# A two-block decoder in one launch: x in three column parts, first three weight pieces in quarters, tables between later pieces, operand halves from PSUM, own banks for unit 1

### What does this kernel compute?

```python
D_MODEL, SEQ, DEPTH, EPS = 1024, 256, 2, 1e-6

def rms_norm(x, g):
    y = x * lax.rsqrt(jnp.mean(x * x, axis=-1, keepdims=True) + EPS)
    return y * g

def first_block(x, ...):
    for l in range(DEPTH):
        h = rms_norm(x, norm1_g[l])
        proj = h @ w_in[l]                       # 1024 x 3584, seven units of 512 columns
        rq, rk, rv, rg, sq, sk, sv = jnp.split(proj, IN_SPLITS, axis=-1)
        ...                                      # retention and stick-breaking heads
        x = x + jnp.concatenate([ret, sb], axis=-1) @ w_out[l]
        h = rms_norm(x, norm2_g[l])
        x = x + (silu(h @ w_gate[l]) * (h @ w_up[l])) @ w_down[l]
    return rms_norm(x, final_g)
# second_block: the same frame with latent, dilated and neighbourhood attention
```

### Which lines change?

x comes in three column parts (256, 256, 512), each row tile by itself, with quarters of the weights between them, and piece 2 comes in quarters as well. SyncE issues the tables after pieces 4, 5 and 6, and the final gain after piece 7. Each k tile of the first operand has a half bank of its own in rotation over four banks; ScalarE writes its high half straight from PSUM with the gain, and VectorE its low half with one operation from the same PSUM. In both layers of block 1, unit 1 is summed in banks 4 and 5 (`ACC + 2`), so a unit of the first three waits for the banks of the unit two before it. ScalarE squares x after quarter 9.

```diff
...
-        x_loaded = ctx.enter_context(nc.semaphore("x_loaded"))
+        x_loaded = [ctx.enter_context(nc.semaphore(f"x_loaded_{i}")) for i in range(2)]
         consts_loaded = ctx.enter_context(nc.semaphore("consts_loaded"))
...
         warm_ready = ctx.enter_context(nc.semaphore("warm_ready"))
-        quarter_loaded = [ctx.enter_context(nc.semaphore(f"quarter_loaded_{i}")) for i in range(8)]
+        quarter_loaded = [ctx.enter_context(nc.semaphore(f"quarter_loaded_{i}")) for i in range(12)]
         quarter_high = ctx.enter_context(nc.semaphore("quarter_high"))
         quarter_split = ctx.enter_context(nc.semaphore("quarter_split"))
+        tile_t = ctx.enter_context(nc.semaphore("tile_t"))
+        tile_high = ctx.enter_context(nc.semaphore("tile_high"))
+        tile_low = ctx.enter_context(nc.semaphore("tile_low"))
         fin_ready = ctx.enter_context(nc.semaphore("fin_ready"))
         out_ready_act = ctx.enter_context(nc.semaphore("out_ready_act"))
         masks_loaded = ctx.enter_context(nc.semaphore("masks_loaded"))
...
             return buf[:, i // 4, (i % 4) * 512:(i % 4 + 1) * 512]
-        loads = [(rope_b, consts["rope_b"]), (rope_a, consts["rope_a"]),
-                 (rope_r, consts["rope_r"]), (d0, consts["decay0"]), (d1, consts["decay1"]),
-                 (neg_tri, consts["neg_tri"]), (neg_ones, consts["neg_ones"]), (col_mask[:, :], consts["col_mask"])]
+        loads = [(rope_r, consts["rope_r"]), (neg_tri, consts["neg_tri"]), (neg_ones, consts["neg_ones"]),
+                 (d0, consts["decay0"]), (d1, consts["decay1"]),
+                 (rope_b, consts["rope_b"]), (rope_a, consts["rope_a"]), (col_mask[:, :], consts["col_mask"])]
         def width(L, q):
...
                 return Layer(BLOCK_1, q // N1), q % N1
             return Layer(BLOCK_2, (q - DEPTH * N1) // N2), (q - DEPTH * N1) % N2
+        def tile_bank(k):
+            return bank((TR, TR + 1, ACC, ACC + 1)[k % 4])
         def used(L, q):
             return piece_used.by(L, q + 1)
...
             if L.block == BLOCK_2 and use < 9:
                 return bank((PROJ, ACC, ACC + 2)[use % 3] + t)
+            if L.block == BLOCK_1 and use == 1:
+                return bank(ACC + 2 + t)
             return bank(PROJ + t)
...
-            return proj_free[t].by(L, max(0, use - 2) if L.block == BLOCK_2 and use < 10 else use)
+            if L.block == BLOCK_2:
+                return proj_free[t].by(L, max(0, use - 2) if use < 10 else use)
+            return proj_free[t].by(L, max(0, use - 1) if use < 3 else use)
         def step_kind(m):
...
         @block.sync
         def _(sp):
-            for t in range(NT):
-                sp.dma_start(x[:, t, 0:512], x_in[t * P:(t + 1) * P, 0:512]).then_inc(x_loaded, 16)
-            for i in range(8):
-                sp.dma_start(quarter(raw, i), weights[i // 4][:, (i % 4) * 512:(i % 4 + 1) * 512])\
-                    .then_inc(quarter_loaded[i], 16)
-                if i == 1:
-                    for t in range(NT):
-                        sp.dma_start(x[:, t, 512:1024], x_in[t * P:(t + 1) * P, 512:1024])\
-                            .then_inc(x_rest_loaded, 16)
-            for s in range(2):
-                sp.sem_inc(raw_full[s].sem, 16)
-            sp.dma_start(raw[:, 2, :], weights[2]).then_inc(raw_full[2].sem, 16)
+            def x_columns(a, b, loaded):
+                for t in range(NT):
+                    sp.dma_start(x[:, t, a:b], x_in[t * P:(t + 1) * P, a:b]).then_inc(loaded, 16)
+            def quarters(*those):
+                for i in those:
+                    sp.dma_start(quarter(raw, i), weights[i // 4][:, (i % 4) * 512:(i % 4 + 1) * 512])\
+                        .then_inc(quarter_loaded[i], 16)
...
                 sp.wait_ge(split_ready.sem, q - RING + 1)
+                if q < 2 * RING:
+                    sp.sem_inc(raw_full[q % RING].sem, 16)
                 sp.dma_start(raw[:, q % RING, 0:n], weights[q][:, 0:n]).then_inc(raw_full[q % RING].sem, 16)
+            def tables(some):
+                for dst, src in some:
+                    sp.dma_start(dst, src).then_inc(consts_loaded, 16)
+            x_columns(0, 256, x_loaded[0])
+            quarters(0)
+            x_columns(256, 512, x_loaded[1])
+            quarters(1, 2)
+            x_columns(512, 1024, x_rest_loaded)
+            quarters(3, 4, 5, 6, 7, 8, 9, 10, 11)
             next_piece(RING)
             next_piece(RING + 1)
+            tables(loads[:3])
+            next_piece(RING + 2)
+            tables(loads[3:])
+            next_piece(RING + 3)
+            sp.dma_start(mask_stage, masks).then_inc(masks_loaded, 16)
             sp.dma_start(gain2[:, :, :], gains2).then_inc(gain2_loaded, 16)
-            for dst, src in loads:
-                sp.dma_start(dst, src).then_inc(consts_loaded, 16)
-            sp.dma_start(mask_stage, masks).then_inc(masks_loaded, 16)
+            next_piece(RING + 4)
             sp.dma_start(gain_row, g_mid.partition_broadcast(P)).then_inc(final_gain_in, 16)
             sp.dma_start(gain_mid[:, :], g_mid.rearrange("(k p) -> p k", p=P),
                          allow_slow_non_contiguous=True).then_inc(mid_gain_in, 16)
-            for q in range(RING + 2, PIECES):
+            for q in range(RING + 5, PIECES):
                 next_piece(q)
             for j in range(3):
...
             for n in (512, 256):
                 nc.tensor.matmul(bank(PROJ)[:, 0:n], xf[:, 0, 0:P], xf[:, 0, 0:n], start=True, stop=True)
             pe.wait_ge(ident_loaded, 16)
-            pe.wait_ge(x_loaded, 16 * NT)
-            pe.sem_inc(x_ready.sem, 2)
             for layer in range(DEPTH):
                 L = Layer(BLOCK_1, layer)
-                if layer == 0:
-                    norm1(L, (0, 1))
-                def first_piece(q, k0, between=None):
+                def tiles_t(ks):
+                    for k in ks:
+                        if k >= 4:
+                            pe.wait_ge(tile_low, k - 3)
+                        for t in range(NT):
+                            mm = nc.tensor.transpose(tile_bank(k)[:, t * P:(t + 1) * P],
+                                                     x[:, t, k * P:(k + 1) * P], ident[:, :])
+                        mm.then_inc(tile_t, 1)
+                def first_piece(q, between):
                     for kk in range(4):
+                        k = 4 * (q % 2) + kk
                         pe.wait_ge(quarter_split, 4 * q + kk + 1)
-                        if kk % 2 == 0:
-                            pe.wait_ge(*xl_ready.by(L, (k0 + kk) // 2 + 1))
+                        if q < 2:
+                            pe.wait_ge(tile_low, k + 1)
                         for t in range(NT):
-                            if k0 + kk == 0:
-                                pe.wait_ge(*proj_free[t].by(L, 0))
-                            mm = split_product(bank(PROJ + t), xh, xl, k0 + kk, t, columns(4, 512, kk, 0, 512),
-                                               q, k0 + kk == 0, k0 + kk == 7)
-                            if (k0 + kk, t) == (7, 0):
+                            if k == 0:
+                                pe.wait_ge(*bank_freed(L, q // 2, t))
+                            mm = split_product(proj_bank(L, q // 2, t), xh, xl, k, t, columns(4, 512, kk, 0, 512),
+                                               q, k == 0, k == 7)
+                            if (k, t) == (7, 0):
                                 mm.then_inc(proj_full[0].sem, 1)
-                        if between and kk == 1:
-                            between()
+                        if kk in between:
+                            between[kk]()
                     mm.then_inc(piece_used.sem, 1)
+                def x_second():
+                    pe.wait_ge(x_loaded[1], 16 * NT)
+                    pe.sem_inc(x_ready.sem, 2)
+                    tiles_t((2, 3))
...
                     pe.sem_inc(x_ready.sem, 2)
-                    norm1(L, (2, 3))
+                    tiles_t((4, 5, 6, 7))
                 def heads_t(n, s):
...
                 if layer == 0:
-                    first_piece(0, 0, x_rest)
-                    first_piece(1, 4)
+                    pe.wait_ge(x_loaded[0], 16 * NT)
+                    tiles_t((0, 1))
+                    nc.tensor.matmul(bank(PROJ)[:, 0:P], xf[:, 0, 0:P], xf[:, 0, 0:P], start=True, stop=True)
+                    x_second()
+                    first_piece(0, {2: x_rest})
+                    pe.sem_inc(tr_full.sem, 4)
+                    first_piece(1, {})
+                    first_piece(2, {})
                 else:
                     project(L, 0, 0, 0, last=False, left_ready=0, between=lambda: norm1(L, (2, 3)))
                     project(L, 1, 0, 4, first=False, left_ready=2)
-                project(L, 2, 1, 0, last=False)
+                    project(L, 2, 1, 0, last=False)
                 project(L, 3, 1, 4, first=False)
```

(70 more changed lines are left out.)

### What does the profiler show before the change?

How to read it: one execution, slowest core, us unless ns; L and a number is a source line. 1 busy time by engine, 2 the same in 40 slices (tenths; PEclk the granted TensorE clock), 3 DMA queues, 4 the chain that set the end, 5 groups by cost and what they waited for, 6 DMA issues and landing times.

```text
span 1588.5 us, 18655 instructions
## 1 busy us (share of the span) xinstructions
PE 1567.9 (99%) x7684; PEld 1304.7 (82%) x7684; DVE 1037.2 (65%) x1309; ACT 769.4 (48%) x891; POOL 39.8 (3%) x28
## 2 busy tenths in 40 slices
PE   7999999999999999999999999999999999999997
PEld 5888888888888888888888888888888888888886
DVE  4778656666875656965556875656865547776555
ACT  5655444456454444664445354444664444454443
POOL 0000000001000000000020100000000020100000
PEclk9999999999999999999999999999999999999999
DMA  8435555554355554443543455554543633555551
GB/s 298 175 109 189 196 188 191 178 186 159 108 210 186 185 188 150 165 157 133 143 137 131 163 209 185 185 189 152 185 136 131 160 132 123 186 204 193 183 195 55
DMA packets 54243, 267.23 MB, mean 168 GB/s; under 512 B 18704, under 2 KB 19344, under 8 KB 24208
## 3 DMA queue, kind: packets, MB, share of 16 engines
q1 hardware_dynamic: 40784, 262.02, 46.5%
q10 hardware_dynamic: 13376, 4.02, 1.9%
HBM read 264.98 MB, written 1.05 MB: 167 GB/s over the span
## 4 chain that ended last, share of the span: by engine, by line
PE 93%; DVE 4%; ACT 1%; DMA 1%; issue 1%; SPq 0%; DVEq 0%; ACTq 0%
PE psum L404 27%; PE psum L406 27%; PE psum L405 26%; PE psum L442 4%; PE psum L802 2%; PE psum L796 1%; PE psum L496 1%; PE psum L770 1%; DMA raw<-in_weights 1%; PE psum L752 1%; DVE wl L1251 1%; PE psum L758 1%; PE psum L614 0%; PE psum L598 0%; ACT wh L895 0%
## 5 line engine op out<-in xcount | busy, mean ns | idle before, releaser
L1251 DVE TENSOR_TENSOR wl<-raw,wh 128x2048 fp32r<-128x2048 f32 (+1 forms) x250 | 560.8, 2246 | 276.6 <-ACT wh L895 273.6
L895 ACT ACTIVATE wh<-raw 128x2048 fp32r<-128x2048 f32 (+1 forms) x250 | 467.1, 1873 | 398.1 <-PE psum L406 384.0
L404 PE MATMUL psum<-wh,xh 128*128 128x512 f32 (+1 forms) x1632 | 647.4, 397 | 8.8 <-ACT work L929 3.7
L406 PE MATMUL psum<-wh,xl 128*128 128x512 f32 (+1 forms) x1632 | 633.1, 388 | 0.0
L405 PE MATMUL psum<-wl,xh 128*128 128x512 f32 (+1 forms) x1632 | 632.0, 387 | 0.0
L404 PEld LDWEIGHTS psum<-wh,xh 128*128 128x128 f32 x1632 | 307.1, 188 | 78.0 <-issue 15.9
L406 PEld LDWEIGHTS psum<-wh,xl 128*128 128x128 f32 x1632 | 306.8, 188 | 63.2
L405 PEld LDWEIGHTS psum<-wl,xh 128*128 128x128 f32 x1632 | 307.5, 188 | 57.6
L1375 DVE COPY arena<-psum 128x512 f32<-128x512 f32 x100 | 61.9, 643 | 159.6 <-PE psum L442 144.9
L404 PE MATMUL psum<-wh,ah 128*128 128x512 f32 (+1 forms) x360 | 140.3, 390 | 0.0
L406 PE MATMUL psum<-wh,al 128*128 128x512 f32 (+1 forms) x360 | 139.4, 387 | 0.0
(11 more groups left out here) (159 smaller groups left out, 1054.7 us busy)
## 6 DMA issues: line engine op xcount, KB each, us to landing
raw<-in_weights SPq DMA_DIRECT2D x234, 1024.0 KB, 4.8
raw<-in_weights SPq DMA_DIRECT2D x10, 512.0 KB, 3.6
raw<-in_weights SPq DMA_DIRECT2D x4, 832.0 KB, 4.3
arena<-in_rpb ACTq DMA_DIRECT2D x32, 96.0 KB, 8.1
raw<-in_weights SPq DMA_DIRECT2D x8, 256.0 KB, 6.8
raw<-in_weights SPq DMA_DIRECT2D x2, 768.0 KB, 4.5
x<-in_x SPq DMA_DIRECT2D x4, 256.0 KB, 4.5
out<-arena SPq DMA_DIRECT2D x3, 256.0 KB, 3.1
```

Of the source, the lines that this page charges most:

```text
L404: nc.tensor.matmul(dst, lh, right(wh, slot), start=start, stop=False)
L406: return nc.tensor.matmul(dst, ll, right(wh, slot), start=False, stop=stop)
L895: nc.scalar.activation(wh[:, slot, 0:n], raw[:, slot, 0:n], ACT.Copy).then_inc(high_ready.sem, 1)
L1251: nc.vector.tensor_tensor(wl[:, slot, 0:n], raw[:, slot, 0:n], wh[:, slot, 0:n].bitcast(F32), ALU.subtract).then_inc(split_ready.sem, 1)
```

### What were the times without the change?

| | us |
|---|---|
| median of 3 runs | 1591.19 (1590.44 to 1591.41) |
| the profiled execution, its own time | 1590.36 |
| its span in the profile | 1588.5 |
| TensorE busy (matmul) | 1567.9 (99% of the span) |
| VectorE busy | 1037.2 (65%) |
| ScalarE busy | 769.4 (48%) |
| share of TensorE in the chain that ended last | 93% |

### Faster or slower?

Run time stayed within half a per cent, down by 0.34%.

| | before | after |
|---|---|---|
| median, us | 1591.69 (7 runs) | 1585.49 (7 runs, 1584.78 to 1587.40) |
| ratio to before, 95% interval | | 0.9966 (0.9956 to 0.9975) |
| the profiled execution, its own time | 1590.36 | 1585.16 |
| its span | 1588.5 | 1583.4 |
| TensorE busy | 1567.9 | 1568.0 |

The account below looks back on a forecast made before the run. TensorE was taken to bound the kernel, busy 1567.9 of 1588.5 us, so only idle time could be won. Gains of 3.7, 1.1 and 0.5 to 0.7 us, about 5.5, less a possible 0.3, were put at 5.4 net: 1585.8 us, range 1584.0 to 1588.0.

Parts of the forecast that it names:

- banks of its own for unit 1: 3.7 us: At units 1 and 2, TensorE's waits of 2.81 and 0.93 us for copies out of shared banks go, winning 3.7 us.
- operand halves straight from PSUM: 1.1 us: In the first operand's split, one VectorE pass per tile removes TensorE waits of 0.79 and 0.29 us, about 1.1 us.
- less of x ahead of the first quarter: 0.5 to 0.7 us: At the kernel's start, loading less x first brings the first product, at 8.69 us before, forward by 0.5 to 0.7 us.
- tables spread over pieces 4 to 7 fit: In the load queue, tables cause no wait: a piece takes 5.4 us to multiply and about 3.0 us to move.
- piece 3 is split just when TensorE wants it: 0.3 us: At about 27 us, ScalarE's squaring of x between quarters 9 and 10 delays piece 3's split, perhaps costing 0.3 us.
- The way to a slower kernel: At the start, gaps keep the clock at half for 40 more products, losing 8 us: 1593.8 us; slower, chance 0.03.

### Why was the prediction right?

Right were the direction, the time (1585.8 us forecast, 1585.49 measured) and the view that only idle time of TensorE at the start of the kernel is at stake. Two terms were too small and one step failed, and their errors nearly cancel: the terms gave a lead of 6.71 us instead of 5.3 to 5.5, and a wait that the forecast did not have took back 1.74 us, which leaves 4.97. That the forecast comes within 0.3 us of the measured time is therefore in part luck, and the measure itself leaves room: the medians are 6.2 us apart, the spans of the profiled executions 5.1 us.

Below, a piece is one load of weights (1 MB, 24 matmuls of TensorE), which ScalarE and VectorE split into a high and a low half before TensorE takes it; a unit is two pieces, summed in the same PSUM banks. The lead is how much earlier than in the kernel before a piece starts.

**The main cause.** The change removes waits of TensorE and, with them, moves the load queue out of their way; the gain needs both. There are two chains. One is TensorE's own, with its waits for ScalarE's copies out of PSUM and for the split operand. The other is the load queue's: weight pieces with tables of constants ahead of some of them, the high and low halves, and behind those, in VectorE's order, the copy that frees a PSUM bank for TensorE's next transposes. Before, the two ended within about half a microsecond of each other, at 45 us. When only unit 1 got banks of its own, TensorE was 3.48 us ahead by piece 4 and lost all of it waiting 3.49 us for VectorE's copy; the kernel took 1592.17 us (ratio 1.0005, 0.9995 to 1.0014). With these banks and the tables spread between later pieces, and the old start of the kernel, it took 1587.14 us (0.9974, 0.9963 to 0.9985), and all 2.94 us of its lead at piece 4 were still there at piece 5. For the new start (x in three parts, piece 2 in quarters, operand halves straight from PSUM) the traces show the rest, a lead of 4.97 instead of 2.94 us at piece 5; of the times, 1585.49 against 1587.14 us, the intervals overlap. The spread tables alone, without the banks, were not run; in the kernel before, TensorE had no wait at that copy that they could have removed.

**The step "banks of its own for unit 1: 3.7 us".** Unit 1 no longer waits until unit 0 has been copied out of the same banks, and unit 2 no longer waits for unit 1. As waits removed, the size was near: the lead grew by 3.0 us at piece 2 and by 1.3 us at piece 4. But as a gain it held only because other parts of the change moved the queue as well. The forecast took each wait as time to win and did not ask which chain ended next behind it. Undoing the banks in the changed kernel cost 4.2 us of span (1589.47 us), with 3.71 us idle and then seven matmuls at half clock, 1.6 us more.

**The steps "operand halves straight from PSUM: 1.1 us" and "less of x ahead of the first quarter: 0.5 to 0.7 us".** Together the two gave 2.44 us of lead by the second half of piece 1, where 1.6 to 1.8 were forecast; 0.74 of it is the earlier first product. Kernels that do the same up to there differ by up to 1.0 us at piece 1, with how long the first products stay at half clock, so the sizes of these two are known no better than that. With the operand taken through SBUF again, piece 2 started 1.7 us later and piece 5 0.5 us later; the kernel took 1587.49 us, an interval that overlaps that of the change.

**The step that failed: "tables spread over pieces 4 to 7 fit".** It compared the time to move one piece (3.0 us) with the time to multiply one (5.4 us), as an average. From 16 to 41 us the DMA engines were 89% busy or more, with pieces, tables and masks together, and piece 6 landed 7.6 us after its issue. TensorE then waited 1.47 us for a copy queued on VectorE behind the split of that piece, and the lead fell from 6.71 to 4.97 us. With all tables but the first issued behind piece 9 and the masks behind piece 15 this wait vanished and the kernel took 1583.67 us (0.9954, 0.9937 to 0.9970; span 1581.4). Piece 6 then landed 3.4 us earlier: 1.1 us because SyncE, not held up by issuing tables, issued it earlier, and 2.3 us because it took 5.3 instead of 7.6 us from there. With only the masks and gains moved from behind piece 6 to behind piece 15 the wait stayed, at 1.09 us: 1585.70 us, with ScalarE starting on piece 6 at 35.07 instead of 35.15 us. In these runs what stood ahead of a load in its queue counted, and what stood behind it did not.
On this the Trainium skill ("DMA: Bandwidth & Descriptors", Queues, rings and completion order) says that each DMA engine takes descriptors in ring order, though they may complete out of order; these two runs agree with the first part.

**The step "piece 3 is split just when TensorE wants it: 0.3 us".** No such wait occurred; its split was done at 26.3 us and the piece started at 26.74. The sum did not carry this term through either: 5.5 less 0.3 is 5.2 us, and 5.4 was written, which is 0.2 us of the agreement with the measured time. (24 x 0.23 is 5.5 and not 5.4 us; 5.4 is what the trace shows for a piece.)

**The way to a slower kernel** was a clock kept at half speed by gaps at the start. In the changed kernel matmuls start 0.43 us apart up to 10.65 us and 0.23 apart from 11.06 on; before, that came at 12.1. The mechanism exists all the same, at another place: with the banks undone in the changed kernel, the granted clock was 0.50 after the 3.71 us idle.
The Trainium skill ("TensorE: Matmul & The Clock Gate", What's actually happening) has the array fall to half rate, 1.2 GHz, when idle, and be released by activity; this run agrees with both.

### What carries over to other kernels?

When a wait is to be removed, follow the engine on to its next wait and ask what sets that one. If it is a second chain of about the same length, here a load queue with constants ahead of the weights, the wait only moves, and both have to be shortened. And look at an in-order engine's program for small copies that stand behind a large operation which depends on a load.

### What was not expected of the hardware?

- After 2.81 us of idle time in the kernel before, TensorE went on at full clock (0.23 us per matmul), and so it did after 3.49 us in the kernel before with the banks alone. After 3.71 us in the changed kernel with the banks undone it went on at half, and seven matmuls ran at half rate. Against the kernel before, a wait 0.9 us longer cost 2.5 us.
- In the changed kernel the windows from 9 to 11 us record a granted clock of 1.00 while the matmuls there start 0.43 us apart, twice the 0.23 us seen later. In the kernel before, the same spacing stands beside a granted clock of 0.51. At the start, the spacing of the rows is the surer sign of the clock.

```profile
9.00:11.00 2.00, 2.00 (x6) 1.60 (x5) 1.84 (x4) 1.37 (x4) 0.00 (x0) 1.00 0.95 244
```

```profile
9.37 0.63 PE L429 MATMUL psum<-wh,xh 128*128 128x512 f32 x1
9.80 0.63 PE L430 MATMUL psum<-wl,xh 128*128 128x512 f32 x1
```

- Three kernels with the same first 20 us kept the first products 0.43 us apart for different times: up to 11.38 us in the kernel before, 12.22 us with the banks alone and 13.30 us with banks and spread tables. That moved piece 1 from 17.09 to 17.53 and 18.08 us, as much as some of the terms of the forecast.
